# Turning the modulation blocks onto partitions: a VectorE transpose and small sums in place of float32 products on TensorE

### Which function is being tuned?

```python
for l in range(2):
    mod = silu(c) @ w_ada[l] + b_ada[l]              # (B, 3 * 2048)
    shift, scale, gate = split(mod, 3)
    h = rms_norm(y, norm_w[l]) * (1 + scale) + shift
    y = y + gate * mixer(h)                          # attention, two convolutions, pooling, merge, w_out
```

### What was edited?

`ada_turn` and its selector are gone. Where VectorE copied the bank it now runs a transpose, which turns each 32 x 32 block within itself: channel 32b + p of the k-th partial sum then lies on partition 32k + p, at column 32b for the first condition and 32b + 1 for the second. `ada_col` reads the four partial sums from the partitions 32k of the turned block and adds them on partitions 0 to 31 (`acolT`, 32 x 32), and then four additions of the bias write each quarter of the channels to its own 32 partitions of `modT`. In the opening the order of the filler products changes: one group of 16 goes, the last group has 20 where it had 12, they write to the bank that isn't in use, and TensorE waits for the transpose of the seventh block before it fills over that bank.

```diff
@@ -550,18 +549,10 @@
                     w_last[n] = (pe_tile, key + (q,))
                     ins.then_inc(*pe_tile.up(key + (q,)))
 
-            def ada_turn(la, nb, brow, bank=None):
-                key = ("adat", la, nb)
-                b = claim(key, dve_tile, key) if bank is None else take([bank], key, dve_tile, key)
-                pe.wait_ge(dve_tile, ("ada", la, nb))
-                for j in range(4):
-                    ins = t.matmul(bk(b, j * 2, j * 2 + 2), lhsT=brow[:, j * 128:(j + 1) * 128], rhs=sel, start=True, stop=True)
-                ins.then_inc(*pe_tile.up(key))
-
-            def spin(n):
+            def spin(n, b):
 
                 for _ in range(n):
-                    t.matmul(psum[:, 7 * 512 + 256:8 * 512], lhsT=early_v(0)[:, 0:128], rhs=hT_v(0, 0, 0, 256), start=True, stop=True)
+                    t.matmul(bk(b, 256, 512), lhsT=early_v(0)[:, 0:128], rhs=hT_v(0, 0, 0, 256), start=True, stop=True)
 
             def square_sum(src, made, key, freed):
                 pe.wait_ge(*made)
...
@@ -717,8 +708,6 @@
                         x0, x1 = d_mark(gs, i), d_mark(gs, i + 1)
                         x2 = x1 if gs.GEN else x0 + 16
                         dense(x0, x2)
-                    if i >= 1 and ada_block(l, g, i - 1):
-                        ada_turn(*ada_block(l, g, i - 1), brow_v(g), bank=4)
                     if i < n_it:
                         h, parts = head_parts(gs, i)
                         for part in parts:
...
@@ -833,8 +822,6 @@
                             b = claim(key, dve_tile, key)
                             group(bk(b), [(bw[:, c, :], y_v(g, i, c, *sl(th))) for c in range(8)], key)
                             w_last[nb] = (pe_tile, key)
-                            if th == 0 and i == 1 and j % 2 == 0 and ada_merge(l, g, j - 2):
-                                ada_turn(*ada_merge(l, g, j - 2), brow_v(g), bank=7)
                         if ada_merge(l, g, j):
                             ada(*ada_merge(l, g, j), (2 * (j % 2) + th,), bank=7)
                     if (l, g) == (0, 0) and j == 8:
...
@@ -904,22 +888,19 @@
                 place(("ada", 0, ADA_FIRST[6], q))
             for q in range(4):
                 place(("ada", 0, ADA_FIRST[7], q))
-            ada_turn(0, ADA_FIRST[5], brow0_v(5))
             for q in range(3):
                 early_part(q)
             for q in (1, 2, 3):
                 ada(0, ADA_FIRST[6], (q,))
-                spin(16)
+                if q < 3:
+                    spin(16, 7)
             for q in range(4):
                 ada(0, ADA_FIRST[7], (q,))
-                if q < 3:
-                    spin(16)
-            for i in (6, 7):
-                ada_turn(0, ADA_FIRST[i], brow0_v(i))
-            pe.wait_ge(dve_tile, ("adat", 0, ADA_FIRST[6]))
-            spin(12)
+                if q == 0:
+                    pe.wait_ge(dve_tile, ("ada", 0, ADA_FIRST[6]))
+                spin(16 if q < 3 else 20, 6)
             early_part(3)
-            for k in range(14):
+            for k in range(13):
                 pe.wait_ge(d_const[k], "c")
             for l, g in ORDER:
                 if (l, g) != ORDER[0]:
...
@@ -1319,13 +1300,26 @@
             def ada_row(la, nb, out):
                 key = ("ada", la, nb)
                 dve.wait_ge(pe_tile, key + (3,))
-                copy(out, bk(bank_of[key]), key)
-
-            def ada_col(la, nb):
+                own()
+                d.transpose(out=out, in_=bk(bank_of[key])).then_inc(*dve_tile.up(key))
+
+            def ada_col(la, nb, turned):
 
                 key = ("adat", la, nb)
-                dve.wait_ge(pe_tile, key)
-                tt_(modT[la][:, nb * 8:nb * 8 + 8], bk(bank_of[key], 0, 8), baT[la][:, nb * 8:nb * 8 + 8], ALU.add, key)
+                part = lambda k: turned[32 * k:32 * k + 32].rearrange("p (b r) -> p b r", r=32)[:, :, 0:2]
+                total = acolT[0:32].rearrange("p (b r) -> p b r", r=2)
+                own()
+                tt_(total, part(0), part(1), ALU.add, key + (1,))
+                for k in (2, 3):
+                    own()
+                    tt_(total, total, part(k), ALU.add, key + (k,))
+                own()
+                by_quarter = acolT[0:32].rearrange("p (j a r) -> p a j r", a=4, r=2)
+                for a in range(4):
+                    rows = slice(32 * a, 32 * a + 32)
+                    cols = lambda v: v[rows, nb * 8:nb * 8 + 8].rearrange("p (j r) -> p j r", r=2)
+                    tt_(cols(modT[la]), by_quarter[:, a], cols(baT[la]), ALU.add, key + ("m", a))
+                dve_tile.at[key] = dve_tile.n
                 if 4 <= nb < 8:
                     own()
                     q = nb - 4
...
@@ -1544,7 +1538,7 @@
                         out = PT_v(g, j // 4 % 2).rearrange("p (k q) -> p k q", q=512)[:, 8:10, j % 4 * 128:j % 4 * 128 + 128]
                         copy(out, tail_v().rearrange("p (k q) -> p k q", k=2), (l, g, "pc", j, 8))
                     if 0 <= j < n_it and ada_block(l, g, j):
-                        ada_col(*ada_block(l, g, j))
+                        ada_col(*ada_block(l, g, j), brow_v(g))
                     if i < n_it:
                         s0 = (i % 8) * 4
                         s = ssum[:, s0:s0 + gs.R]
...
@@ -1896,31 +1890,30 @@
                                         op0=ALU.mult, op1=ALU.add).then_inc(*dve_tile.up((0, 0, "na", th * 16 + k)))
 
             def first_row(i):
-                if i >= 2:
-                    dve.wait_ge(pe_tile, ("adat", 0, ADA_FIRST[i - 2]))
                 ada_row(0, ADA_FIRST[i], brow0_v(i))
 
             first_adds(1, 8)
             first_row(0)
             first_adds(8, 16)
             first_row(1)
-            for k in (5, 9):
+            for k in (4, 8):
                 dve.wait_ge(d_const[k], "c")
-            ada_col(0, ADA_FIRST[0])
+            for i in range(2):
+                ada_col(0, ADA_FIRST[i], brow0_v(i))
+            first_scales(0, 4)
+            first_apply(0)
             for i in range(2, 6):
-                first_scales(4 * (i - 2), 4 * (i - 1))
+                if i < 5:
+                    first_scales(4 * (i - 1), 4 * i)
                 first_row(i)
-                ada_col(0, ADA_FIRST[i - 1])
-                if i % 2 == 0:
-                    first_apply(i // 2 - 1)
-            ada_col(0, ADA_FIRST[5])
-            first_apply(2)
-            first_row(6)
-            first_row(7)
-            ada_col(0, ADA_FIRST[6])
-            ada_col(0, ADA_FIRST[7])
+                ada_col(0, ADA_FIRST[i], brow0_v(i))
+                if i % 2 == 1:
+                    first_apply(i // 2)
+            for i in (6, 7):
+                first_row(i)
+                ada_col(0, ADA_FIRST[i], brow0_v(i))
             first_apply(3)
-            for k in range(14):
+            for k in range(13):
                 dve.wait_ge(d_const[k], "c")
             for l in range(2):
                 d.tensor_scalar(out=qnws[l][:], in0=pvs[l][:, PV["qnw"]:PV["qnw"] + 4], scalar1=SC, scalar2=None, op0=ALU.mult).then_inc(*dve_tile.up(("qnws", l)))
```

More of the change, by code:

```diff
@@ L103, in build_program @@
     chmask = di("chmask", [128, 128], BF16)
-    sel_in = di("sel", [128, 2])
     rope = di("rope", [128, 1024])
@@ L123, in build_program @@
         chm_t = sb("chm_t", [128, 128], BF16)
-        sel_t = sb("sel_t", [128, 2])
+        acolT = sb("acolT", [128, 32])
         pvs = [sb(f"pv{l}", [128, NPV]) for l in range(2)]
@@ L140, in build_program @@
         psum = es.enter_context(nc.psum_tensor("psum", [128, 8 * 512], F32))
-        ones, phm, sel = ones_t[:], phm_t[:], sel_t[:]
+        ones, phm = ones_t[:], phm_t[:]
         S = lambda n: Signal(nc, es, n, plan)
@@ L146, in build_program @@
         w_copied = [S(f"w_copied{i}") for i in range(NW)]
-        d_const = [S(f"d_const{i}") for i in range(14)]
+        d_const = [S(f"d_const{i}") for i in range(13)]
         d_x = [S(f"d_x{i}") for i in range(16)]
@@ L891, in pe_program @@
             pe.wait_ge(act_tile, "cond")
-            for k in (0, 4):
-                pe.wait_ge(d_const[k], "c")
+            pe.wait_ge(d_const[0], "c")
             for i, nb in enumerate(ADA_FIRST[:6]):
                 ada(0, nb)
-                if i > 0:
-                    ada_turn(0, ADA_FIRST[i - 1], brow0_v(i - 1))
                 if i == 1:
@@ L1276, in last_output @@
                 root(1)
-            act.wait_ge(d_const[12], "c")
+            act.wait_ge(d_const[11], "c")
             act.wait_ge(dve_tile, "cz")
@@ L1765, in merge @@
                                 if th == 0 and j % 2 == 0 and ada_merge(l, g, j - 2):
-                                    ada_col(*ada_merge(l, g, j - 2))
+                                    ada_col(*ada_merge(l, g, j - 2), brow_v(g))
                         own()
@@ L2072, in output @@
                     d_yo[k].at[(l, g, "last")] = d_yo[k].n
```

(9 more changed lines are left out.)

### What did one profiled run look like?

The page is one execution under the profiler, slowest core; times in us unless marked ns, Lnnn a source line. Parts: engine busy times, 40 slices in busy tenths (PEclk is TensorE's granted clock), DMA queues, the critical chain, the costliest instruction groups (busy, mean ns, idle before and its releaser), DMA issues.

```text
span 4870.4 us, 68840 instructions; the slowest of 8 cores (4864.4 to 4870.4 us)
## 1 busy us (share of the span) xinstructions
PE 4753.1 (98%) x25128; PEld 2291.0 (47%) x25128; DVE 2091.4 (43%) x3430; ACT 1217.8 (25%) x2049; POOL 740.0 (15%) x1398
## 2 busy tenths in 40 slices
PE   2999999999999999999999999999999999999998
PEld 1455554444444445544444555544444444554445
DVE  4356655532222343643234665654222224365324
ACT  2255513111111123322114553221111112322111
POOL 1111111111111111111111011111111110111110
PEclk7999999999999999999999999999999999999999
DMA  9956769879888876676495444887777777546865
GB/s 198 198 113 139 155 144 204 168 166 188 181 170 191 194 212 164 189 207 195 151 240 126 104 108 90 175 183 151 162 162 162 162 150 218 152 150 200 245 195 139
DMA packets 326778, 828.31 MB, mean 170 GB/s; under 512 B 97944, under 2 KB 111384, under 8 KB 326192
## 3 DMA queue, kind: packets, MB, share of 16 engines
q0 software_dynamic: 192288, 693.98, 63.0%
q1 hardware_dynamic: 134160, 129.91, 8.8%
HBM read 856.80 MB, written 259.78 MB: 229 GB/s over the span
## 4 chain that ended last, share of the span: by engine, by line
PE 96%; DMA 3%; DVE 1%; SPq 0%; issue 0%; ACT 0%; POOL 0%; DVEq 0%; ACTq 0%; POOLq 0%
PE psum L502 46%; PE psum L515 26%; PE psum L704 10%; PE psum L856 6%; PE psum L657 2%; PE psum L658 2%; DMA arena<-w_ada 1%; PE psum L667 1%; PE psum L756 1%; PE psum L883 1%; DMA arena<-w_kpe 1%; PE psum L548 0%; DMA arena<-x 0%; PE psum L531 0%; PE psum L673 0%; PE psum L558 0%
## 5 line engine op out<-in xcount | busy, mean ns | idle before, releaser
L502 PE MATMUL psum<-arena 128*128 128x512 bf16 (+1 forms) x10656 | 2252.9, 371 | 0.4 <-DVE ssum L1552 0.4
L502 PEld LDWEIGHTS psum<-arena 128*128 128x128 bf16 x10656 | 1023.9, 98 | 1206.6 <-issue 10.2
L515 PE MATMUL psum<-arena 128*128 128x512 bf16 x5952 | 1301.6, 379 | 0.0
L1314 DVE TENSOR_TENSOR arena<-psum,arena 128x512 f32<-128x512 f32 (+1 forms) x564 | 389.2, 691 | 1643.7 <-PE psum L502 1423.6
L1011 ACT ACTIVATE arena<-psum 128x512 f32<-128x512 f32 (+2 forms) x832 | 485.2, 591 | 2172.0 <-PE psum L502 1560.4
L515 PEld LDWEIGHTS psum<-arena 128*128 128x128 bf16 x5952 | 580.2, 98 | 692.5 <-issue 8.2
L1314 DVE TENSOR_TENSOR arena<-arena 128x512 f32<-128x512 f32 (+8 forms) x1022 | 652.6, 654 | 171.7 <-DMA arena<-x 49.6
L704 PE MATMUL psum<-arena 128*128 128x512 bf16 x2304 | 523.0, 379 | 0.0
L983 POOL DMA_DIRECT2D arena<-wcopy x406 | 215.0, 530 | 1214.7 <-PE psum L502 605.5
L983 POOL DMA_DIRECT2D arena<-w_in x298 | 158.7, 533 | 1506.5 <-PE psum L502 729.5
L704 PEld LDWEIGHTS psum<-arena 128*128 128x128 bf16 x2304 | 218.6, 98 | 234.9
(11 more groups left out here) (104 smaller groups left out, 2025.8 us busy)
## 6 DMA issues: line engine op xcount, KB each, us to landing
wcopy<-arena POOLq DMA_DIRECT2D x366, 512.0 KB, 12.5
arena<-wcopy POOLq DMA_DIRECT2D x366, 512.0 KB, 4.8
arena<-w_in POOLq DMA_DIRECT2D x300, 512.0 KB, 11.1
arena<-w_ada POOLq DMA_DIRECT2D x96, 512.0 KB, 14.4
arena<-w_bproj POOLq DMA_DIRECT2D x64, 512.0 KB, 9.1
arena<-scr SPq DMA_DIRECT2D x128, 256.0 KB, 8.4
arena<-w_out POOLq DMA_DIRECT2D x48, 512.0 KB, 10.0
arena<-x SPq DMA_DIRECT2D x80, 256.0 KB, 11.9
```

Of the source, the lines that this page charges most:

```text
L502: ins = t.matmul(out, lhsT=a, rhs=b, start=(i == 0), stop=(i == len(pairs) - 1))
L515: ins = t.matmul(bk(b), lhsT=wv[:, k, :], rhs=hT_v(g, k, *sl(th)), start=(k == 0), stop=(k == 15))
L1314: d.tensor_tensor(out=out, in0=x, in1=y, op=op).then_inc(*dve_tile.up(key))
```

### What were the times without the change?

| | |
|---|---|
| Time, median of 3 | 4874.58 us |
| Profiled execution | 4871.45 us, span 4870.4 us |
| TensorE products busy | 4753.1 us (98%) |
| VectorE busy | 2091.4 us (43%) |
| ScalarE busy | 1217.8 us (25%) |
| TensorE, 300 to 1300 us (attention, convolutions) | busy 995.59 us of 1000.00, VectorE 500.29 |
| TensorE, 1300 to 1600 us (merge) | busy 300.00 us of 300.00, VectorE 77.63 |
| Chain that ended last | TensorE 96%, DMA 3%, VectorE 1% |
| Granted clock of TensorE, 8 cores | 0.993 to 0.994 |

### Did it help?

The edit hardly moved the run time (-0.37%).

The changed kernel takes 4856.33 us, against 4874.58 us before: 18.25 us less, ratio 0.9963 with a 95% interval of 0.9950 to 0.9977. The profiled execution spans 4855.7 us on its slowest core (4870.4 us before). Averaged over the eight cores, the span falls from 4866.9 to 4851.0 us, by 15.9 us.

A forecast was written before the change was run, and what follows sets the result against it. The prediction took the kernel to be bound by TensorE, busy in 98% of the span. It summed 15.2 + 1.0 + 1.3 = 17.5 us, so 4874.6 - 17.5 = 4857 us, with a range of 4850 to 4865 us.

The forecast's parts named there:

- An instruction taken from TensorE's queue in that stretch comes off the end.: From 300 to 1600 us TensorE idles only some 4 us, so removed instructions shorten the kernel unless VectorE makes it wait.
- 16 x 0.95 = 15.2 us for the products: Sixteen later modulation blocks each lose four float32 products against the selector, 0.95 us of TensorE per block: 15.2 us saved.
- 1 us for TensorE's waits around the turn: In nine attention blocks the extra wait behind the turn may give up to 3.8 us; 1 us of it was counted.
- The 0.42 us wait of the head product: In attention the next head product waits 0.42 us more, because VectorE's softmax reciprocal stood behind the turn; up to 3.8 us.
- Transpose 0.7 to 1.4 us: VectorE's transpose in place of its 0.69 us copy: taken as 0.7 to 1.4 us, delaying the attention maximum slightly.
- VectorE's additions fit into the time in which it waited for the turn: Three dependent and four independent adds replace one: about 1.3 us, where VectorE already idled 1.38 us.
- 1.3 us from the opening: Behind the last opening block: one filler group less (1.9 us), some 0.5 us transpose wait more, new chain about as long.
- The strongest way to the other side: Transpose out of PSUM takes about 3 us, delays nine attention steps some 2 us each, stretches the opening twice: about 4880 us.
- The sum of 17.5 us: Total predicted gain: 15.2 us for products, 1.0 us for waits in attention, 1.3 us for the opening.

### Why was the prediction right in the main and where it was wrong?

The main cause of the measured gain is that TensorE, which bounds the kernel from 250 to 1650 us, no longer runs four float32 products in each of 16 modulation blocks there. With such products put back in its queue, read by nobody, the kernel took 4869.65 us, so 13.3 of the 18.25 us were lost again. With only the opening put back it took 4856.16 us, no longer than the changed kernel. On a core that waits for no modulation weights, the two kernels differ by 15.8 us between 250 and 1650 us, and not at all after it.

- **An instruction taken from TensorE's queue in that stretch comes off the end.** It did, and nothing of it was given back later.
- **16 x 0.95 = 15.2 us for the products, one group of four for each of the 16 blocks.** The mechanism was right and the size was off. 0.95 us is how long the group is busy; in the queue it takes 0.81 us from its start to the next start, because the ends of neighbouring groups overlap. The term is 16 x 0.81 = 13.0 us.
- **1 us for TensorE's waits around the turn** (the four products and VectorE's addition behind them). This was too small: 15.8 - 13.0 = 2.8 us. About 0.6 us is TensorE's wait for the copy ahead of the last turn in attention. The kernel with the idle products has that wait too, and is still 2.1 us faster in attention than the kernel before (363.2 against 365.3 us). What it lacks is VectorE waiting for the result. Some 1 us of this lies at the last two blocks of attention (0.42 us of it the wait for the softmax reciprocal), and the rest is some 0.13 us inside the head products behind each other turn; on two of the eight cores the trace names the reciprocal for five of these too. In the merge the kernel with the idle products is no faster than the kernel before (1045.0 against 1044.9 us).
- **The 0.42 us wait of the head product, which the prediction priced at up to nine times that.** In one profile row the head product waited for VectorE; taken over the whole attention, that wait stands once on six of eight cores, and six times, 1.3 us in all, on the other two. It was right not to count 3.8 us for it, though the wait recurs, small, at the other turns.
- **Transpose 0.7 to 1.4 us.** It takes 0.72 us, against 0.69 us for the copy. The Trainium skill, "Vector Engine (DVE) Microarchitecture Reference", section 3.8, says that the 32 x 32 transpose is pipelined "to sustain one element per cycle per lane"; the trace agrees, as the transpose of 512 elements per partition takes 0.03 us more than their copy.
- **VectorE's additions fit into the time in which it waited for the turn.** They take 1.58 us instead of the 1.3 us forecast (an independent small addition comes every 0.19 us, not every 0.1), and the idle time was 1.38 us, so the reciprocal is 0.3 us late. TensorE doesn't feel it: with the transpose and the additions taken out the attention stretch is 356.7 us, with them 356.8 us. But the room is used up: with everything done twice the kernel took 4867.86 us, 11.5 us more than the changed kernel.
- **1.3 us from the opening.** This step failed. Up to the last block TensorE gains 1.08 us (a filler group less, a wait for the transpose of the block before more), but the chain behind it is 0.34 us longer, so 0.74 us is left. And TensorE now idles 2.4 us there instead of 1.0 to 1.3 us. Behind it the granted clock fell to half (1.2 GHz) on five of eight cores (on the slowest core its mean from 152 to 158 us is 0.75, and 1.00 before the change), which costs 1.1 to 1.6 us and turns the gain into a loss there; with the pause filled by 18 more filler products no core fell and all eight had the 0.74 us. The Trainium skill says in "TensorE: Matmul & The Clock Gate", section "What's actually happening", that the clock is set by how busy the engine has been recently; by that rule a longer pause is what does it, and the trace agrees.
- **The strongest way to the other side**, a transpose out of PSUM of about 3 us that delays the softmax, didn't happen, but such a delay does cost time: with 1.6 us more work for VectorE ahead of the reciprocal, and one more transpose ahead of the maximum, attention took 14.2 us longer.

The sum of 17.5 us was near the measured 18.25 us partly by luck: on an undisturbed core it is 13.0 + 2.8 us from the later blocks and between +0.7 and -0.9 us from the opening. The rest is chance of the slowest core. The waits for modulation weights in attention differ from core to core (0 to 2.7 us in the profiled execution before, 0 to 3.0 us after), and so does the arrival of the first weights. And on the slowest core of the kernel before the clock fell to half for a short stretch behind the last turn of attention, which cost 1.7 us (1046.6 against 1044.9 us from there to the output products); that turn and its wait of 0.63 us are gone. The prediction had no such term.

### What carries over to other kernels?

Where one engine is busy for nearly all of a stretch, price an instruction in its queue by the distance from its start to the next start, not by its busy time, and look whether the engine that reads its result stood waiting for it. Moving small work to an engine with idle time is free only up to that idle time within the step: count the dependent chain between the wait that it fills and the next instruction that somebody needs. When a filler for TensorE is cut, compare the pause that is left with the longest that the kernel had at that place before without its clock falling.

### What did the runs show of the hardware?

- A pause of 2.4 to 2.8 us in TensorE's work was followed by a short stretch at half clock on 5 of 8 cores of the changed kernel, on all 8 with VectorE's work doubled and on 5 of 8 with it taken out, three kernels with the same opening. In a fourth, with idle float32 products in attention alone, it fell on three of the six cores that were at full clock ahead of it. What sets the fallen cores apart from the others is open. With pauses of 1.0 to 1.3 us at the same place it fell on none of 16 cores, with 0.45 to 0.66 us on none of 8.
- Shorter pauses can be enough elsewhere. Where TensorE waited 0.60 us and, 0.7 us of work later, 0.63 to 0.66 us ahead of four small float32 products, the clock then fell on 1 of 8 cores of the kernel before and on 3 of 8 with the idle products. In the five kernels without products there it fell on none of 40 cores.
- A float32 product of 128 x 128 by 128 x 2 shows as two records, each with a weight load of 0.19 us at full clock. Four products take 0.81 us of the queue.
- VectorE adds 32 x 32 float32 numbers in 0.18 us and 32 x 8 in 0.16 us, with its two inputs on different partitions from each other and from the output. The small independent ones come every 0.19 us, the dependent ones every 0.28 us.
